# Local attention of a two-layer backbone: masks ahead of the scores, a second bank for the second key head's neighbour scores, and transposes and values one unit further behind

## The edit

The neighbour scores and the context scores of a unit get banks of their own. For neighbours the mask is now written first, for each key head one product over all neighbour tiles at once with a band of three tiles, whose middle one is zero, and the scores are added to it. The second key head's neighbour scores alternate between banks 2 and 4, and its context scores between two halves of bank 3. So its mask waits for the exponentials of two units before, the first key head's mask for its own exponential of the unit before, and the context scores, now last, for both exponentials of the unit before. PE's order becomes scores of u, transposes of u-2, values of u-3. The weights `p` have three buffers for two. The transposes have banks 5 and 6, and the fifth tile's transposes share bank 7 with the output, with waits that keep them apart. DVE does the maxima of a unit before the division of the unit before it, where it did the division first.

```diff
@@ -2419,13 +2419,36 @@
         NU = len(pairs)
         KV = 2
 
-        def key_tiles(t):
-
-            ctx = [(k, None) for k in range(NC)]
-            return ctx if t < NC else ctx + [(k, {-1: 0, 0: None, 1: 1}[k - t]) for k in (t - 1, t, t + 1) if NC <= k < NT]
+        def near_tiles(u):
+
+            t = pairs[u][0]
+            return [] if t < NC else [k for k in (t - 1, t, t + 1) if NC <= k < NT]
+
+        def context_first(u, kv):
+
+            return kv == 1 and u % 2 == 1
+
+        def key_tiles(u, kv):
+
+            near, ctx = near_tiles(u), list(range(NC))
+            return ctx + near if context_first(u, kv) else near + ctx
+
+        def tiles(u):
+            return NC + len(near_tiles(u))
 
         def width(u):
-            return len(key_tiles(pairs[u][0])) * P
+            return tiles(u) * P
+
+        def near_place(u, kv):
+
+            n = len(near_tiles(u)) * P
+            return (4, slice(0, n)) if context_first(u, kv) else (2 * kv, slice(BANK - n, BANK))
+
+        def context_place(u, kv):
+
+            return (3, slice(BANK - NC * P, BANK)) if context_first(u, kv) else (2 * kv + 1, slice(0, NC * P))
+
+        TURN, FIFTH, OUT = 5, 7, slice(2 * P, 3 * P)
 
         def turn_banks(u):
 
@@ -2438,18 +2461,20 @@
             def tile(name, shape, dt=F32):
                 return own.enter_context(env["sbuf"](f"d_{name}", shape, dt))
 
-            p = tile("p", [P, 2, KV, 5 * P])
+            p = tile("p", [P, 3, KV, 5 * P])
             aT = tile("aT", [P, 2, KV, 5, P])
             stat = tile("st", [P, 4, 5, KV])
             anti = tile("anti", [P, 2 * KV])
-            band = tile("band", [P, 2, P], F32R)
+            band = tile("band", [P, 3 * P], F32R)
             same = tile("same", [P, P], F32R)
 
             def rows(kv):
                 return slice(64 * kv, 64 * kv + 64)
 
-            def scores_of(kv, n):
-                return ps[:, 2 * kv:2 * kv + 2, :].rearrange("p b n -> p (b n)")[:, 0:n]
+            def scores_of(kv, u):
+                first = 3 if context_first(u, kv) else 2 * kv
+                at = BANK - NC * P if context_first(u, kv) else BANK - len(near_tiles(u)) * P
+                return ps[:, first:first + 2, :].rearrange("p b n -> p (b n)")[:, at:at + width(u)]
 
             def sink(u):
                 g = pairs[u][1]
@@ -2457,64 +2482,77 @@
 
             @block.gpsimd
             def _(pool):
-                pool.tensor_copy(band[:, :, :], C(env, "band").rearrange("p (a b) -> p a b", a=2)).then_inc(masks.sem, 1)
                 pool.tensor_copy(same[:, :], C(env, "ident")).then_inc(masks.sem, 1)
+                pool.memset(band[:, P:2 * P].bitcast(F32), 0.0).then_inc(masks.sem, 1)
+                for side in range(2):
+                    pool.tensor_copy(band[:, 2 * side * P:(2 * side + 1) * P], C(env, "band")[:, side * P:(side + 1) * P]).then_inc(masks.sem, 1)
 
             @block.tensor
             def _(pe):
+                def mask(u, kv):
+                    near = near_tiles(u)
+                    bank, at = near_place(u, kv)
+                    c = (near[0] - pairs[u][0] + 1) * P
+                    pe.matmul(ps[:, bank, at], same[:, :], band[:, c:c + len(near) * P], start=True, stop=False, skip_group_check=True)
+
+                def products(u, k0, k1, place, start):
+                    t, g = pairs[u]
+                    for kv in range(KV):
+                        bank, at = place(u, kv)
+                        last = pe.matmul(ps[:, bank, at], qkT[rows(kv), g, t * P:(t + 1) * P], qkT[rows(kv), 2, k0 * P:k1 * P],
+                                         start=start, stop=True, tile_position=(64 * kv, 0), skip_group_check=True)
+                    return last
+
                 def scores(u):
-                    t, g = pairs[u]
-                    kt = key_tiles(t)
+                    near = near_tiles(u)
                     if u == 0:
-                        pe.wait_ge(masks.sem, 2)
+                        pe.wait_ge(masks.sem, 4)
+                    if near:
+                        if u >= 2:
+                            pe.wait_ge(exped.sem, KV * (u - 1))
+                        mask(u, 1)
+                        if u >= 1:
+                            pe.wait_ge(exped.sem, KV * (u - 1) + 1)
+                        mask(u, 0)
+                        products(u, near[0], near[-1] + 1, near_place, False)
                     if u >= 1:
                         pe.wait_ge(exped.sem, KV * u)
-                    masked = [(n, m) for n, (k, m) in enumerate(kt) if m is not None]
-                    pieces = [(0, 2)] + ([(2, min(4, len(kt)))] if len(kt) > 2 else []) + ([(4, 5)] if len(kt) > 4 else [])
-                    for a, b in pieces:
-                        for kv in range(KV):
-                            k0 = kt[a][0]
-                            last = pe.matmul(ps[:, 2 * kv + a // 4, a % 4 * P:(a % 4 + b - a) * P], qkT[rows(kv), g, t * P:(t + 1) * P],
-                                             qkT[rows(kv), 2, k0 * P:(k0 + b - a) * P], start=a % 4 == 0, stop=not masked,
-                                             tile_position=(64 * kv, 0), skip_group_check=True)
-                    for kv in range(KV):
-                        for n, m in masked:
-                            last = pe.matmul(ps[:, 2 * kv + n // 4, n % 4 * P:(n % 4 + 1) * P], same[:, :], band[:, m, :],
-                                             start=False, stop=True, skip_group_check=True)
-                    last.then_inc(s_mm.sem, 1)
+                    products(u, 0, NC, context_place, True).then_inc(s_mm.sem, 1)
 
                 def turns(u):
-                    n = width(u) // P
+                    n = tiles(u)
                     if u >= 1:
                         pe.wait_ge(t_kept.sem, before(u))
                     for kv in range(KV):
                         pe.wait_ge(normed.sem, KV * u + kv + 1)
                         for k in range(min(n, 4)):
-                            last = pe.transpose(ps[:, 4 + kv, k * P:(k + 1) * P], p[:, u % 2, kv, k * P:(k + 1) * P], C(env, "ident"))
+                            last = pe.transpose(ps[:, TURN + kv, k * P:(k + 1) * P], p[:, u % 3, kv, k * P:(k + 1) * P], C(env, "ident"))
                         last.then_inc(t_mm.sem, 1)
                     if n > 4:
+                        if u >= 2:
+                            pe.wait_ge(o_kept.sem, u - 1)
                         for kv in range(KV):
-                            last = pe.transpose(ps[:, 6, kv * P:(kv + 1) * P], p[:, u % 2, kv, 4 * P:5 * P], C(env, "ident"))
+                            last = pe.transpose(ps[:, FIFTH, kv * P:(kv + 1) * P], p[:, u % 3, kv, 4 * P:5 * P], C(env, "ident"))
                         last.then_inc(t_mm.sem, 1)
 
                 def value(u):
-                    t, g = pairs[u]
-                    kt = key_tiles(t)
                     pe.wait_ge(t_kept.sem, before(u + 1))
                     if u >= 1:
                         pe.wait_ge(o_kept.sem, u)
-                    for n, (k, _) in enumerate(kt):
+                    for n in range(tiles(u)):
                         for kv in range(KV):
-                            last = pe.matmul(ps[rows(kv), 7, 0:P], vD[:, k, rows(kv)], aT[:, u % 2, kv, n, :],
-                                             start=n == 0, stop=n == len(kt) - 1, tile_position=(0, 64 * kv))
+                            last = pe.matmul(ps[rows(kv), FIFTH, OUT], vD[:, key_tiles(u, kv)[n], rows(kv)], aT[:, u % 2, kv, n, :],
+                                             start=n == 0, stop=n == tiles(u) - 1, tile_position=(0, 64 * kv), skip_group_check=True)
                     last.then_inc(o_mm.sem, 1)
 
                 for u in range(NU):
                     scores(u)
-                    if u >= 1:
-                        turns(u - 1)
                     if u >= 2:
-                        value(u - 2)
+                        turns(u - 2)
+                    if u >= 3:
+                        value(u - 3)
+                turns(NU - 2)
+                value(NU - 3)
                 turns(NU - 1)
                 value(NU - 2)
                 value(NU - 1)
@@ -2522,30 +2560,33 @@
             @block.scalar
             def _(act):
                 def keep(u):
-                    n = width(u) // P
+                    n = tiles(u)
                     if u >= 2:
                         act.wait_ge(o_mm.sem, u - 1)
                     for kv in range(KV):
                         act.wait_ge(t_mm.sem, before(u) + kv + 1)
                         act.activation(aT[:, u % 2, kv, 0:min(n, 4), :],
-                                       ps[:, 4 + kv, 0:min(n, 4) * P].rearrange("p (k t) -> p k t", t=P), ACT.Copy).then_inc(t_kept.sem, 1)
+                                       ps[:, TURN + kv, 0:min(n, 4) * P].rearrange("p (k t) -> p k t", t=P), ACT.Copy).then_inc(t_kept.sem, 1)
                     if n > 4:
```

(31 more changed lines are left out.)

## What the kernel has to compute

```python
def window_gqa(pl, pc, qn_g, kn_g, sink, rows, cols, with_ctx):
    ...
    s_loc = jnp.einsum('bnqhgd,bnkhd->bnhgqk', qb, kw).astype(F32) * scale
    a_idx = jnp.arange(BLOCK)[:, None]
    j_idx = jnp.arange(3 * BLOCK)[None, :]
    kpos = jnp.arange(nb)[:, None, None] * BLOCK - WINDOW + j_idx[None]
    band = (j_idx - a_idx >= 0) & (j_idx - a_idx <= 2 * WINDOW)
    valid = band[None] & (kpos >= 0) & (kpos < t)
    s_loc = jnp.where(valid[None, :, None, None], s_loc, -jnp.inf)
    s_ctx = jnp.einsum('bnqhgd,bchd->bnhgqc', qb, kc).astype(F32) * scale
    logits = jnp.concatenate([s_loc, s_ctx, jnp.broadcast_to(sk, s_loc.shape[:-1] + (1,))], axis=-1)
    p = jax.nn.softmax(logits, axis=-1)
    o = (jnp.einsum('bnhgqk,bnkhd->bnqhgd', p[..., :3 * BLOCK], vw.astype(F32))
         + jnp.einsum('bnhgqc,bchd->bnqhgd', p[..., 3 * BLOCK:3 * BLOCK + lc], vc.astype(F32)))
    ...
```

## Baseline

| | before |
|---|---|
| median of 3 runs | 2355.69 us (2351.66 to 2362.31) |
| profiled execution | 2361.77 us, span 2360.0 us |
| PE busy | 1982.8 us (84%) |
| PE weight loads | 1645.9 us (70%) |
| DVE busy | 1354.0 us (57%) |
| ACT busy | 986.9 us (42%) |
| scores, L2477 | first 864.7 us, last 2126.8 us |

### Its profile

How to read it: one execution, slowest core, us unless ns; L and a number is a source line. 1 busy time by engine, 2 the same in 40 slices (tenths; PEclk the granted TensorE clock), 3 DMA queues, 4 the chain that set the end, 5 groups by cost and what they waited for, 6 DMA issues and landing times. The chain is left out here.

```text
span 2360.0 us, 37578 instructions
## 1 busy us (share of the span) xinstructions
PE 1982.8 (84%) x14664; PEld 1645.9 (70%) x14664; DVE 1354.0 (57%) x2545; ACT 986.9 (42%) x2076; POOL 500.3 (21%) x642
## 2 busy tenths in 40 slices
PE   5799789897777868898987987989987777688988
PEld 3678777786665647787865877878776566577767
DVE  5146428668878367322765356168578783672257
ACT  5143332336868436311224333332348684362121
POOL 2203325311010100322214124245120101002212
PEclk8899899898979979999997999989999898799999
DMA  9840350140000410313339611510420003102231
GB/s 396 281 145 2 84 166 2 52 118 12 1 1 1 137 42 1 90 54 120 119 113 317 210 40 35 163 55 2 106 73 1 1 1 121 58 1 72 72 125 54
DMA packets 69614, 203.25 MB, mean 86 GB/s; under 512 B 8096, under 2 KB 11456, under 8 KB 65984
## 3 DMA queue, kind: packets, MB, share of 16 engines
q0 software_dynamic: 38016, 93.34, 14.0%
q1 hardware_dynamic: 26240, 98.08, 11.6%
q10 hardware_dynamic: 5184, 9.44, 1.1%
HBM read 180.83 MB, written 19.92 MB: 85 GB/s over the span
## 5 line engine op out<-in xcount | busy, mean ns | idle before, releaser
L762 PE MATMUL ps<-ring_lo,h_hi 128*128 128x512 f32 (+3 forms) x800 | 269.5, 337 | 0.0
L762 PE MATMUL ps<-h_hi,ring_lo 128*128 128x512 f32 (+1 forms) x688 | 251.2, 365 | 0.0
L2362 DVE TENSOR_REDUCE a_st<-ps 128x1 f32<-128x1280 f32 (+1 forms) x144 | 196.7, 1368 | 42.9 <-PE ps L2247 42.3
L2315 ACT ACTIVATE ring<-ps,a_st 128x1280 f32<-128x1280 f32 (+1 forms) x144 | 177.5, 1233 | 54.6 <-DVE a_st L2362 54.3
L2247 PE MATMUL ps<-a_k,a_q 128*128 128x512 f32 (+1 forms) x400 | 126.3, 426 | 53.0 <-ACT ring L2315 48.6
L762 PEld LDWEIGHTS ps<-ring_lo,h_hi 128*128 128x128 f32 x800 | 156.5, 196 | 13.7 <-issue 1.0
L762 PE MATMUL ps<-h_hi,g_proj_wh 128*128 128x512 f32 (+1 forms) x400 | 149.1, 373 | 12.2 <-DMA g_proj_xl<-h_low 9.8
L762 PE MATMUL ps<-g_proj_xl,g_proj_wh 128*128 128x512 f32 (+1 forms) x400 | 148.5, 371 | 0.0
L762 PEld LDWEIGHTS ps<-h_hi,ring_lo 128*128 128x128 f32 x688 | 130.4, 190 | 21.4
L2264 PE MATMUL ps<-cst,ring 128*128 128x128 f32 x656 | 106.2, 294 | 43.7 <-ACT ring L2324 17.7
L2247 PEld LDWEIGHTS ps<-a_k,a_q 128*128 128x128 f32 x400 | 73.5, 212 | 82.1 <-ACT ring L2315 65.8
(11 more groups left out here) (379 smaller groups left out, 5271.6 us busy)
## 6 DMA issues: line engine op xcount, KB each, us to landing
ring<-in_w SPq DMA_DIRECT2D x14, 2048.0 KB, 7.9
a_proj_xl<-h_low POOLq DMA_DIRECT2D x64, 320.0 KB, 3.2
ring<-in_w SPq DMA_DIRECT2D x32, 512.0 KB, 3.7
b_proj_xl<-h_low POOLq DMA_DIRECT2D x22, 640.0 KB, 4.5
d_proj_xl<-h_low POOLq DMA_DIRECT2D x32, 320.0 KB, 3.2
h_low<-h_low SPq DMA_DIRECT2D x32, 256.0 KB, 4.5
yT<-in_w SPq DMA_DIRECT2D x16, 512.0 KB, 7.0
g_proj_xl<-h_low POOLq DMA_DIRECT2D x32, 256.0 KB, 5.8
```

What stands on the lines that cost most here:

```text
L762: last = pe.matmul(out, left, right, start=k == 0 and j == 0, stop=k == KT - 1 and j == 2)
L2315: act.activation(p(u, c, n), ps[:, 3 * c:3 * c + 3, :].rearrange("p b n -> p (b n)")[:, 0:n], ACT.Exp, bias=st[:, 0:1], accum_out=st[:, 1: ...
L2362: dve.tensor_reduce(stat[:, u % SLOTS, c, 0:1], ps[:, 3 * c:3 * c + 3, :].rearrange("p b n -> p (b n)")[:, 0:n], AX.X, ALU.max, negate=Tru ...
```

## Forecast, written ahead of the run

A loop over two units was to bound local attention at 4.45 us per unit. Units save 13 us, the start 1 to 2, the drain costs about 2.7 per layer: about 10 us less, 2345 us, 8 in 10 between 2334 and 2354.

## Measured

About level: a run takes 0.28% less time than it did.

| | before | after |
|---|---|---|
| median of 20 runs | 2356.87 us (2351.66 to 2363.62) | 2352.37 us (2341.04 to 2363.40) |
| ratio to before | | 0.9972 (95%: 0.9962 to 0.9983) |
| profiled span | 2360.0 us | 2351.1 us |
| first layer's local attention | 94.6 us | 87.7 us |
| second layer's local attention | 83.5 us | 79.1 us |

The ratio says 6.6 us less (4.0 to 9.0), or 0.28%; the two medians as they stand differ by 4.5 us, which lies inside that interval. A layer's local attention is counted from DVE's first instruction in it, the scaling of the sinks, to the end of its last output copy; a unit is counted from one start of the maxima to the next.

A forecast was written before the change was run, and what follows sets the result against it.

The forecast's parts named there:

- the drain: End of each layer's local attention: one more round of transposes, copy and values, costing about 2.7 us per layer.
- no clear difference: Whole kernel's time within 0.5% of the time before; chance 0.51.
- The old loop: Local attention, from second exponential through scores to the copy of transposed weights: falls from 4.90 to some 3.65 us.
- PE alone: PE's own work in one local-attention unit, transposes, values, masks and scores: 4.1 to 4.2 us.
- A loop over two units: Context scores, exponentials, weights' copy, then transposes, values, masks, neighbour scores: 8.9 us for two units, 4.45 each.
- Units and start: Local attention: 0.45 us saved in 24 full units, perhaps 0.3 in 8 edge units, 13 us; start 1 to 2 more.

## Afterwards

### Why the prediction was right in its range and where it missed

**The main cause of the outcome.** The gain comes from the new order of the scores, with the banks that it needs, and not from the further lag. With masks and neighbour scores off the way from the second exponential to the next maxima, a full unit fell from 4.90 to 4.35 us (4.31 and 4.38 in turn), and there it met PE's own work of 4.31 us. The further lag then had nothing left to win and gave back a part: the drain of each layer grew from 7.72 to 10.18 us. With the order of the scores and the old lag the unit took 4.385 us, the two local attentions took 163.0 us in sum where the whole change took 166.7 and the kernel before 178.1, and the time was 0.9944 of before where the whole change, measured alongside, was at 0.9965. With the lag alone the unit stayed at 4.90 us and the kernel became slower, 1.005 of before.

**The forecast.** It was 2345 us, between 2334 and 2354, no clear difference being the likeliest; measured were 2352.37 us and a ratio of 0.9972 (0.9962 to 0.9983). Direction and range held, the range with 2 us to spare, but the gain was put at 10 us and 6.6 (4.0 to 9.0) came. The stages themselves gained 11.4 us in the profiles; that part of this would not reach the time was no step of the forecast, and that the range still covered it was in part luck.

**The old loop would fall and cease to be the limit.** Right. The waits in steady stretches of 45 and 44 us show it, before and then after (engine, line, what it waited for, us in total, times, longest; before, L2477 are the scores and L2543 the exponentials, after, L2529 the transposes and L2574 the copy of the fifth tile's weights):

```profile
PEld ps L2477 <- ACT d_p L2543: 7.8, 9, 1.1
PE ps L2477 <- ACT d_p L2543: 5.6, 9, 0.8
```

```profile
PEld ps L2529 <- ACT d_aT L2574: 3.4, 8, 0.7
...
PE ps L2529 <- ACT d_aT L2574: 0.5, 2, 0.3
```

PE waited 5.6 us for exponentials before; after, it waits under 1 us, and for the copy of the transposed weights.

**PE alone would need 4.1 to 4.2 us.** Too low; it needs 4.31. The term that missed is the masks: 0.4 us was worked out from 512-column products that followed each other every 0.23 us in the projections, and the two 384-column masks hold PE for 0.55 us. In the changed kernel with each head's transposes waiting only for their own bank's copy, leaving the masks out brought a full unit from 4.31 to 3.76 us, so they do cost 0.55 us. The columns were priced rightly: two masks of 256 columns, at the edges, took 0.43 us, 0.12 less for 256 columns fewer, as in the projections (0.11). What the term lacked is some 0.2 us for the pair on top of 0.35 for its 768 columns. Narrower masks did not save it, as they need four products for two (4.355 us for 4.31). Transposes with values (2.48 us, said 2.5) and scores (1.27, said 1.28) were right. The kernel before already pointed to the 4.31: its unit of 4.90 us had 0.59 us of idle PE in it, and the masks, which the change makes wider, were no cheaper than the old ones (0.55 us for 0.50).

**A loop over two units would set 4.45 us.** The loop exists: full units take 4.31 and 4.38 us in turn, and when the transposes of a head waited only for their own bank's copy, each took 4.31. But it costs 0.03 us per unit, where 0.3 was expected over PE's own work. Two units took 8.69 us where 8.9 were added up: the masks were 0.15 us dearer, and the copy met almost no wait for the output's copy and ended 4.2 us after the start of the maxima, said 4.5. That the two errors pulled against each other was luck, and the unit came out 0.1 us below the forecast.

**The sum of the stages.** Units and start were to save 14 to 15 us and saved 17.0 in the profile (9.7 and 7.3). The drain was to cost 2.7 us per layer and cost 2.46. The masks' preparation, with four small GpSimd instructions for two, put the first maxima 0.3 and 0.4 us later, and was left out of the sum. In all 11.4 us, in both profiles of the changed kernel, where 10 were forecast.

**What did not reach the time.** Of the 11.4 us some 5 (2 to 7) are missing from it, and the forecast had no term for that. One part is seen in the profiles: the stretch behind the second local attention took 224.5 us before and 226.2 and 226.4 us in the two profiles after. It is lost at one place in the gate projections. There PE idles 2.39 us before and 2.37 us after the change, waiting for the split of weights; before, the granted clock stays at 1.00, and after, it falls to 0.50, from 2.4 to 1.2 GHz (windows: length, busy time of PE, PEld, DVE, ACT, POOL, granted clock, DMA share, GB/s; first before, then after):

```profile
2207.37:2209.07 1.70, 0.24 (x2) 0.00 (x0) 0.00 (x0) 0.56 (x2) 0.00 (x0) 1.00 0.29 118
2209.07:2210.77 1.70, 0.77 (x3) 0.67 (x4) 1.52 (x3) 1.70 (x5) 0.15 (x1) 1.00 0.00 0
2210.77:2212.47 1.70, 1.70 (x9) 1.39 (x8) 1.70 (x2) 1.70 (x4) 1.53 (x1) 1.00 0.00 0
```

```profile
2198.48:2200.18 1.70, 0.31 (x1) 0.32 (x2) 1.06 (x2) 1.70 (x4) 0.00 (x0) 0.86 0.00 0
2200.18:2201.88 1.70, 1.70 (x5) 1.31 (x5) 1.70 (x3) 1.70 (x4) 1.39 (x1) 0.50 0.00 0
2201.88:2203.58 1.70, 1.70 (x7) 1.32 (x6) 1.70 (x3) 1.70 (x5) 0.27 (x1) 0.64 0.00 0
```

Behind the idle stretch, in the second window after the change, PE gets through 5 products where it got through 9 at the full clock, in the third window before it. The same fall was there in the second profile of the changed kernel, with the lag alone and without masks, and not with the order of the scores alone, with the waits per bank or with narrow masks on top of those. What decides it was not tried. The Trainium skill, page "TensorE: Matmul & The Clock Gate", section "Part 1: The HAM clock gate", says of the clock that "the default state is throttled, and activity releases the throttle"; the windows after the change agree, with 0.50 behind an idle stretch and the clock rising again in the window that follows; that the kernel before kept 1.00 behind an idle stretch as long stays open. The timed executions point the same way: their mean granted clock was 0.921 with the whole change (32 executions) and 0.920 with the lag alone, against 0.924 before, with the order of the scores alone and with the waits per bank. Over 18 executions of the kernel before, 0.001 less of it went with some 1.1 us more; by that, 2 to 4 us of the missing 5 would be the clock, which is an estimate. The rest stays open: with the same instructions, the stretch ahead of the first local attention took from 859.4 to 864.8 us in the profiles of the kernels with the masks, and the one between the two from 1089.9 to 1093.3, so a single pair of profiles can't say what of it belongs to the change.

**Is a busy PE a full PE?** In a steady stretch after the change PE shows 17.38 us busy of 17.38, its weight loads 12.53:

```profile
2075.65:2093.03 17.38, 17.38 (x161) 12.53 (x162) 14.01 (x41) 12.44 (x32) 0.00 (x0) 1.00 0.01 1
```

That row alone proves little, as the ends of products are modelled, and the same 100% covers the waits for the copy. With the order of the scores alone PE showed 17.52 us busy of 17.54 too, though there, by the timeline, the loop of exponentials, division and maxima sets the unit's 4.385 us. The Trainium skill, page "Perfetto Trace Analysis", section "Identifying the Most-Contended Engine", warns likewise that the busy share of products is no good measure of how near TensorE is to its peak, and looks at the arithmetic done and at weight loads instead; here the weight loads are at 72% where PE is the limit. The proof was to leave the masks out of the changed kernel with its waits split by bank: 0.56 us of PE work less, 0.55 us of unit less.

### What to carry to other kernels

When a loop is shortened, sum up the engine that comes next from the start of one group of instructions to the start of the next one, with what each product costs in its own place, and stop where that sum is met: the second half of this change had 0.04 us per unit left to win. A deeper lag is paid once per stage in its drain (2.46 us here), so it wants many units or a large gain in each; 16 to 20 units at 0.04 us can't pay it. Try the parts of a change by themselves: here one part alone was better than the whole, by 6 us (2 to 10).

### What the runs showed of the hardware that was not expected

- A small group of products cost more than its columns. Products of 512 columns in the projections followed each other every 0.23 us. Two fp32r masks of 384 columns took 0.55 us to the start of the scores, two of 256 columns 0.43 and two of 128 columns 0.37; by the rate of the projections they would be 0.35, 0.23 and 0.12. Four of 128 columns took 0.59 us ahead of the scores, which use half of the rows each, and 0.50 us ahead of the transposes in the kernel before. What the difference is paid for was not tried.
- The second layer's local attention begins at the lower level of TensorE's clock (granted 0.50), and how long it stays there differs with the order of work: 10.5 us before and with the order of the scores alone, about 14 us with the whole change, 24 us with the lag alone. With the lag alone the second and third unit took 6.13 and 6.51 us to the next maxima, for 4.53 and 4.90 before. Windows with the order of the scores alone, where the last one is near the full clock (0.97):

```profile
2042.00:2044.40 2.40, 1.09 (x3) 0.79 (x5) 1.49 (x6) 1.65 (x5) 0.00 (x0) 0.50 0.02 7
2044.40:2048.00 3.60, 3.60 (x18) 2.83 (x14) 2.83 (x9) 1.12 (x3) 0.00 (x0) 0.50 0.00 0
2048.00:2052.00 4.00, 4.00 (x36) 2.72 (x34) 3.20 (x10) 2.58 (x8) 0.00 (x0) 0.97 0.00 0
```

- An idle stretch of 2.4 us in the same place left the clock at 1.00 in one kernel, and in another it fell to 0.50 behind it, and the stretch to the end took 1.7 us longer. It did so again in a second profile.
